# Earlier gate products, eight gather buffers and a shared final normalisation in a decoder block

### What is the reference?

```python
q = (hf @ w_query).reshape(T, PEER_HEADS, 2, PEER_HALF)
s = jnp.einsum('thpd,hpkd->thpk', q, sub_keys)
# top 16 of each half, then the 16 best of their 256 sums, per token and head
gate = jax.nn.softmax(best, axis=-1)
...
u = jnp.take(expert_u, ib, axis=0)              # 128 experts per token, of 16384
act = jnp.einsum('td,thkd->thk', hb, u)
wgt = gb * jax.nn.gelu(act, approximate=False)
vv = jnp.take(expert_v, ib, axis=0)
out = jnp.einsum('thk,thkd->td', wgt, vv)
...
return rmsnorm(x + out, g_final)
```

### Which lines change?

LEAD falls from 24 to 16, two plain units (TURN) follow the turning of the gates, and gate steps begin behind 18 units; 14 plain units instead of 8 follow the last step. The dots are spread over the units from 18 on. GpSimd issues at most one or two gathers a unit. The gathers of expert_v use eight buffers, four of them in the memory of x_high, which is no longer read then. All regions begin at a multiple of 512 bytes from the base, and two small tiles move so that the region behind the small ones begins at a multiple of 256. At the end the root takes both sums of squares as scale and bias, the gain is multiplied in ahead of time for the first half of a row, and each tile is scaled half by ScalarE and half by VectorE as soon as its last block is added.

```diff
@@ -58,12 +58,15 @@
 DENSE = DENSE_T * P
 SLOTS = PH * TOPK
 ROW_BUFS = 4
+VALUE_BUFS = 8
 
 
 STAGES = DENSE // STAGE_TOK
 STEPS = STAGE_TOK // WTOK
-LEAD = 24
-TRAIL = ETILES - LEAD - STEPS * STAGES
+LEAD = 16
+TURN = 2
+FIRST_STEP = LEAD + TURN
+TRAIL = ETILES - FIRST_STEP - STEPS * STAGES
 PIECES = 4
 N_SMALL, N_BIG = 4, 4
 N_UNITS = 1 + KT + 2 * KT + KT + HEADS * (2 * 2 + 4 + 4) + 4 * KT + ETILES + ETILES
@@ -123,7 +126,7 @@
 def dots_by(unit):
 
 
-    return min(SLOTS, max(0, unit - LEAD) * SLOTS // (ETILES - LEAD - 4))
+    return min(SLOTS, max(0, unit - FIRST_STEP) * SLOTS // (ETILES - FIRST_STEP - 4))
 
 
 def sums_by(unit):
@@ -140,7 +143,7 @@
 def program(nc, x, weights, g_mix, g_ffn, g_final, w_s_t, b_s, ln_g, ln_b, w_up, b_alpha, norm_g,
             keys_t, g_ffn_row, expert_u, expert_v, out):
     with ExitStack() as ctx:
-        place = [nc.sbuf_base + 31 & ~31]
+        place = [nc.sbuf_base + 511 & ~511]
 
         def at(name, shape, dtype, offset):
             return nc.alloc_sbuf_tensor_at(name, shape, dtype, offset=offset)
@@ -163,7 +166,7 @@
 
         region_b = room(32)
         xb = at("xb", [P, TT, D], F32, region_b)
-        small = room(2.15625)
+        small = room(1.75)
         region_c = room(0)
         end = nc.sbuf_top
 
@@ -201,8 +204,6 @@
         var = c("var", [P, TT])
         var_root = c("var_root", [P, TT])
         var_inv = c("var_inv", [P, TT])
-        bn = c("bn", [P, TT, NB, 6])
-        mean_var = c("mean_var", [P, TT, 2])
 
 
         c = Region(region_c, end)
@@ -218,6 +219,8 @@
         ws_stage = c("ws_stage", [P, P])
         sgu_act = c("sgu_act", [P, 2, T])
         sgu_sum = c("sgu_sum", [P, T])
+        bn = c("bn", [P, TT, NB, 6])
+        mean_var = c("mean_var", [P, TT, 2])
 
         c = Region(kept, end)
         k_inv = c("k_inv", [P, DT, T])
@@ -289,7 +292,8 @@
 
 
         fetched = [at(f"fetched{n}", [P, D], F32, where) for n, where in enumerate((
-            region_x + 24 * 1024, region_x + 56 * 1024, region_c + 24 * 1024, region_c + 32 * 1024))]
+            region_x + 24 * 1024, region_x + 56 * 1024, region_c + 24 * 1024, region_c + 32 * 1024,
+            region_x, region_x + 8 * 1024, region_x + 16 * 1024, region_x + 40 * 1024))]
         gffn_all = at("gffn_all", [P, D], F32, region_x + 56 * 1024)
 
         act_in = at("act_in", [P, 2, EG, DENSE], F32, region_b)
@@ -297,6 +301,7 @@
         a_high = [at(f"a_high{g}", [P, EG, DENSE], F32R, region_c + g * 12 * 1024) for g in range(2)]
         a_low = [at(f"a_low{g}", [P, EG, DENSE], F32R, region_c + g * 12 * 1024 + 6 * 1024) for g in range(2)]
         gfin = at("gfin", [P, D], F32, region_x + 32 * 1024)
+        junk = [at(f"junk{t}", [P, D], F32, region_x + (t * 8 if t < DENSE_T else 48) * 1024) for t in range(TT)]
 
         bank = [ctx.enter_context(nc.psum_tensor(f"bank{b}", [P, BW], F32)) for b in range(2)]
         twin = ctx.enter_context(nc.psum_tensor("twin", [P, 2 * BW], F32))
...
@@ -478,32 +485,45 @@
                 low_part(0)
 
 
-            fetches = Count()
-
-            def fetch(table, slot):
-
-                n = fetches.next()
-                if n > ROW_BUFS:
-                    pool.wait_ge(rows_used, n - ROW_BUFS)
-                b = (n - 1) % ROW_BUFS
+            def fetch_row(table, slot, b):
+
                 nc.gpsimd.indirect_dma_start(
                     fetched[b][:], None, table,
                     bass.IndirectOffsetOnAxis(slot_i[:, slot:slot + 1], 0)).then_inc(rows_in[b], 16)
 
+            def fetch_u(slot):
+
+                if slot >= ROW_BUFS:
+                    pool.wait_ge(rows_used, slot - ROW_BUFS + 1)
+                fetch_row(expert_u, slot, slot % ROW_BUFS)
+
+            def fetch_v(slot):
+
+                b = slot % VALUE_BUFS
+                if slot >= VALUE_BUFS:
+                    pool.wait_ge(rows_used, SLOTS + slot - VALUE_BUFS + 1)
+                elif b < ROW_BUFS:
+                    pool.wait_ge(rows_used, SLOTS - ROW_BUFS + b + 1)
+                else:
+                    pool.wait_ge(unit_done, AT["values"]["unit"])
+                fetch_row(expert_v, slot, b)
+
             fetched_u, fetched_v = 0, 0
             for n in range(ETILES):
                 low_part((n + 1) % 2)
-                if n == LEAD:
+                if n == LEAD + 1:
                     pool.wait_ge(listed_done, 1)
-                if n >= LEAD:
-                    while fetched_u < SLOTS and fetched_u < dots_by(n) + ROW_BUFS - 1:
-                        fetch(expert_u, fetched_u)
+                if n > LEAD:
+                    wanted = min(SLOTS, dots_by(n) + ROW_BUFS - 1, fetched_u + (1 if n < LEAD + 4 else 2))
+                    while fetched_u < wanted:
+                        fetch_u(fetched_u)
                         fetched_u += 1
             assert fetched_u == SLOTS
             for n in range(ETILES):
                 low_part((n + 1) % 2)
-                while fetched_v < SLOTS and fetched_v < sums_by(n) + ROW_BUFS - 1:
-                    fetch(expert_v, fetched_v)
+                wanted = min(SLOTS, sums_by(n) + VALUE_BUFS // 2, fetched_v + 2)
+                while fetched_v < wanted:
+                    fetch_v(fetched_v)
                     fetched_v += 1
             assert fetched_v == SLOTS
 
@@ -913,6 +933,7 @@
             for src, dst in ((4, idx1_t), (5, idx2_t), (6, gate_high)):
                 ins = nc.scalar.activation(dst[:], bank[src][:, 0:DENSE], ACT.Copy)
             ins.then_inc(slots_kept, 1)
+            pairs(TURN // 2, LEAD)
 
             kept_stages = [Count(), Count()]
 
...
@@ -962,16 +983,15 @@
 
 
             for n in range(TRAIL):
-                if n < PIECES // 2:
-                    keep_stage(STAGES - 1, 1, 2 * n)
-                    keep_stage(STAGES - 1, 1, 2 * n + 1)
-                if n == 3:
+                if n < PIECES:
+                    keep_stage(STAGES - 1, 1, n)
+                if n == TRAIL - 6:
                     for half in range(2):
                         act.wait_ge(stage_out[half], kept_stages[half].now())
                     load_pair(0, 0)
-                if n == 4:
+                if n == TRAIL - 5:
                     load_pair(1, 1)
-                if n == 6:
+                if n == TRAIL - 2:
                     product_high(0)
                 expert_unit(n % 2, ETILES - TRAIL + n)
 
@@ -989,14 +1009,14 @@
                 if n_high > 2:
                     high_part()
 
-            for j in range(2):
-                act.wait_ge(act_stored[j], stored[j].now())
             act.wait_ge(al_done, lows.next())
             load_pair(2, 0)
             n_groups = ETILES // EG
             high_part()
             act.wait_ge(rows_used, SLOTS)
             nc.scalar.activation(slot_act[:], slot_act[:], ACT.Gelu).then_inc(slot_act_done, 1)
+            for j in range(2):
+                act.wait_ge(act_stored[j], stored[j].now())
             product_high(1)
             for _ in range(2):
                 high_part()
@@ -1010,22 +1030,42 @@
                 value_group(i * 2 + 3, 1)
             value_group(n_groups - 4, 0)
             value_group(n_groups - 3, 1, load=False)
-            value_group(n_groups - 2, 0, load=False)
+
+            def last_squares(t, part, start, stop):
+
+                nc.scalar.activation(junk[t][:, start:stop], xa[:, t, start:stop], ACT.Square,
+                                     accum_out=squares[:, part, t:t + 1]).then_inc(sq_done, 1)
 
             def last_root(n, t):
+
                 act.wait_ge(ms_done, 4 + n)
-                nc.scalar.activation(norm_root[:, t:t + 1], norm_ms[:, t:t + 1],
-                                     ACT.Sqrt).then_inc(root_done, 1)
+                act.wait_ge(sq_done, 3 * TT + (2 if n == 0 else 2 + DENSE_T + n))
+                nc.scalar.activation(norm_root[:, t:t + 1], squares[:, 1, t:t + 1], ACT.Sqrt,
+                                     bias=norm_ms[:, t:t + 1], scale=1.0 / D).then_inc(root_done, 1)
+
+            def scale_first(n, t):
+
+                act.wait_ge(inv_done, n + 1)
+                nc.scalar.activation(xb[:, t, 0:D // 2], xb[:, t, 0:D // 2], ACT.Copy,
+                                     scale=norm_inv[:, t:t + 1]).then_inc(scaled, 1)
+
+            def store(n, t):
+
+                act.wait_ge(normed, 2 * TT * NB + n + 1)
+                act.wait_ge(scaled, n + 1)
+                act.dma_start(out[t * P:(t + 1) * P, :], xb[:, t, :]).then_inc(out_done, 16)
 
 
             sparse_t = DENSE_T
             act.wait_ge(sparse_done, 1)
-            square_sum(sparse_t, 0, 0, D - BW)
-            square_sum(sparse_t, 1, D - BW, D)
-            value_group(n_groups - 1, 1, prepare=False, load=False, n_high=2)
+            last_squares(sparse_t, 0, 0, D - BW)
+            last_squares(sparse_t, 1, D - BW, D)
+            value_group(n_groups - 2, 0, load=False)
             last_root(0, sparse_t)
```

(88 more changed lines are left out.)

### What did one profiled run look like?

One profiled execution on the slowest core, in us unless ns is written; L12 is line 12 of the kernel. 1 busy time (PEld: TensorE's weight loads), 2 busy tenths in 40 slices (PEclk: granted clock), 3 DMA queues, 4 the chain that ended last, 5 costly groups with the idle time before them and its releaser, 6 DMA issues.

```text
span 4322.6 us, 52587 instructions
## 1 busy us (share of the span) xinstructions
PE 4261.1 (99%) x20393; PEld 3663.5 (85%) x20393; DVE 2179.3 (50%) x3176; ACT 1184.2 (27%) x1012; POOL 2338.3 (54%) x705
## 2 busy tenths in 40 slices
PE   8999999999999999999999999999999999999997
PEld 7888888877787888878999999999997777777776
DVE  2010035111112022048937999999946666666663
ACT  4322221233233122132342222222222222222222
POOL 3444443333343434433556666666667777777773
PEclk9999999999999999999999999999999999999999
DMA  4233322222223333222336888898887777788772
GB/s 166 97 119 121 121 95 87 96 80 78 87 87 141 121 110 123 97 78 87 138 143 255 328 320 326 320 328 320 324 302 299 300 311 307 302 314 314 304 292 112
DMA packets 201736, 859.60 MB, mean 199 GB/s; under 512 B 16784, under 2 KB 98768, under 8 KB 111312
## 3 DMA queue, kind: packets, MB, share of 16 engines
q1 hardware_dynamic: 62928, 458.26, 28.9%
q0 software_dynamic: 36864, 268.45, 15.9%
q10 hardware_dynamic: 101888, 132.23, 8.6%
HBM read 795.96 MB, written 62.91 MB: 199 GB/s over the span
## 4 chain that ended last, share of the span: by engine, by line
PE 94%; POOL 2%; DVE 1%; ACT 1%; issue 1%; DMA 1%; ACTq 0%; SPq 0%; DVEq 0%; POOLq 0%
PE bank L1558 17%; PE bank L1560 17%; PE bank L1559 17%; PE bank L1582 8%; PE twin L1582 8%; PE twin L1846 4%; PE twin L1850 4%; PE twin L1848 4%; PE bank L1850 4%; PE bank L1846 4%; PE bank L1848 4%; POOL low L458 2%; PE twin L1817 1%; DVE wide L1458 1%; PE twin L1559 1%; PE twin L1560 1%
## 5 line engine op out<-in xcount | busy, mean ns | idle before, releaser
L458 POOL TENSOR_TENSOR low<-raw,high 128x2048 fp32r<-128x2048 f32 x432 | 2005.2, 4642 | 1753.4 <-ACT high L529 1752.4
L529 ACT ACTIVATE high<-raw 128x2048 fp32r<-128x2048 f32 x432 | 828.4, 1918 | 2682.1 <-PE bank L1560 1467.7
L1558 PE MATMUL bank<-x_high,high 128*128 128x384 f32 (+1 forms) x3680 | 1325.0, 360 | 6.9 <-POOL low L458 6.9
L1560 PE MATMUL bank<-x_high,low 128*128 128x384 f32 (+1 forms) x3680 | 1321.5, 359 | 0.0
L1559 PE MATMUL bank<-x_low,high 128*128 128x384 f32 (+1 forms) x3680 | 1321.1, 359 | 0.0
L1558 PEld LDWEIGHTS bank<-x_high,high 128*128 128x128 f32 x3680 | 691.7, 188 | 71.9 <-POOL low L458 5.1
L1560 PEld LDWEIGHTS bank<-x_high,low 128*128 128x128 f32 x3680 | 691.4, 188 | 64.3
L1559 PEld LDWEIGHTS bank<-x_low,high 128*128 128x128 f32 x3680 | 691.6, 188 | 63.1
L1422 DVE TENSOR_SCALAR rows<-iota,idx_t,gate_high 128x128 fp32r<-128x128 f32 x384 | 344.2, 896 | 0.1
L1846 PE MATMUL twin<-high,a_high 128*128 128x512 f32 x768 | 302.9, 394 | 5.3 <-POOL low L458 5.3
L1846 PE MATMUL bank<-high,a_high 128*128 128x512 f32 x768 | 302.8, 394 | 3.0 <-POOL low L458 3.0
(11 more groups left out here) (220 smaller groups left out, 4786.8 us busy)
## 6 DMA issues: line engine op xcount, KB each, us to landing
raw<-weights SPq DMA_DIRECT2D x433, 1024.0 KB, 4.8
act_dram<-act_out ACTq DMA_DIRECT2D x128, 192.0 KB, 3.6
retrieved_dram<-stage ACTq DMA_DIRECT2D x48, 512.0 KB, 6.6
act_in<-act_dram ACTq DMA_DIRECT2D x32, 768.0 KB, 7.7
gates_in<-retrieved_dram ACTq DMA_DIRECT2D x32, 768.0 KB, 9.1
gates_dram<-sgu_act ACTq DMA_DIRECT2D x32, 256.0 KB, 2.1
gate_in<-gates_dram ACTq DMA_DIRECT2D x32, 256.0 KB, 2.7
xa<-x SPq DMA_DIRECT2D x4, 1024.0 KB, 8.1
```

The source lines that it names most:

```text
L458: nc.gpsimd.tensor_tensor(low[:, slot, :], raw[:, slot, :], high[:, slot, :].bitcast(F32), ALU.subtract).then_inc(low_done, 1)
L529: nc.scalar.activation(high[:, slot, :], raw[:, slot, :], ACT.Copy).then_inc(high_done, 1)
L1558: nc.tensor.matmul(o, high[:, slot, w], x_high[:, 0:tiles, k, :], start=(k == 0), stop=False)
L1560: ins = nc.tensor.matmul(o, low[:, slot, w], x_high[:, 0:tiles, k, :], start=False, stop=(k == KT - 1))
```

### What were the times without the change?

| what | before |
|---|---|
| time, median of 3 runs | 4327.67 us (4323.64 to 4332.3) |
| time of the profiled execution | 4324.33 us |
| span of its trace | 4322.6 us |
| TensorE busy | 4261.1 us, 99% |
| VectorE, GpSimd, ScalarE busy | 50%, 54%, 27% |
| granted TensorE clock, mean | 0.996 |
| TensorE waits for low parts of GpSimd (L458): at L1558, and at L1846 | 6.9 us; 5.3 and 3.0 us |
| GpSimd's gathers (L489) wait for VectorE: dots, and sums | 103.0 us; 32.6 us |
| VectorE waits for the turned gates (L1403) | 96.2 us, once |

### What happened to the run time?

The edit saved 1.6% of the run time.

| | before | after |
|---|---|---|
| time, median | 4326.52 us (4323.64 to 4332.3, 4 runs) | 4257.73 us (4256.84 to 4259.21, 4 runs) |
| span of the profiled execution | 4322.6 us | 4256.7 us |
| up to the first matmul of the value stage | 3209.9 us | 3200.0 us |
| value stage, from its first matmul's start to its last one's | 1087.0 us | 1044.3 us |
| from there to the end | 25.7 us | 12.4 us |

The ratio is 0.984, with a 95% interval of 0.9823 to 0.9857. The kernel is faster by 69 us, twice what was forecast. Of the 65.9 us by which the two spans differ, 9.9 come from ahead of the value stage, 42.7 from it and 13.3 from the end.

A forecast was written before the change was run, and what follows sets the result against it. TensorE was taken to bound the kernel, busy nearly all the span, so only its stalls and the tail could be won. Gains of 9 + 5.5 + 7 + 14 = 35.5 us gave 4292 us, range 4278 to 4309.

The forecast's parts named there:

- The moved regions: Tiles placed elsewhere in memory by the change: no price found in the profile rows, so their effect was set to zero.
- Value stage, low parts held up by gathers: TensorE idles 3.5 and 3.6 us behind low parts; eight buffers end GpSimd's waits for VectorE: minus 7 us.
- Gate steps: Stage of gate products: dots spread over 106 units instead of 100 give TensorE roughly 0.1 us x 96, some 9 us.
- Entry to the gate steps: TensorE idles 3.0 and 3.0 us around unit 24; issuing one gather a unit, with more slack, saves 5 to 6 us.
- End: After the last matmul: two tiles scaled while TensorE works, the last in about 5 us, same store: minus 14 us.
- The way to a slower kernel: Gate stage: moved tiles make VectorE's row products 0.05 us dearer each, 38 us more, near 4330 us; slower given 0.04.

### Why was the prediction wrong?

The forecast was 4292 us; 4257.73 was measured. The main cause of the outcome, the largest part of it and the one that was left out, is where the operands of the value stage's matmuls begin. In the kernel before, the tiles that hold the gated activations, the weights of the value stage, began at 32 modulo 128 bytes, and each of the stage's 4608 matmuls took 233.3 ns from start to start; the change puts them at a multiple of 128, and each takes 226.7 ns. With only these tiles displaced again in the new kernel (and two gather buffers and the slot lists moved by 64 bytes to make room) it took 4288.49 us, 30.8 us more; with the alignment alone the old kernel took 4299.79 us instead of 4326.07.

- **The moved regions, set to zero because no row had a price for them.** This is the step that failed. The price was 30.6 us in the value stage. A hint of it stood in the trace before: 512-wide matmuls came every 227 ns in the units of the first stages and every 233 ns in the value stage, at the same granted clock, and in that stage just as much behind its last gather as before it. The recorded lengths (389 to 397 against 394 to 397 ns) hide it, and the engine counts as fully busy in both.
- **Value stage, low parts held up by gathers, forecast 7 us.** The wait was right, the size too small: 12.1 us. The forecast took it from idle time, and idle time begins only where a modelled matmul end is past. A matmul is recorded with some 395 ns but the next could start after 233, so each of the 14 waits loses about 160 ns in that count, and the next distance is some 100 ns longer too; idle time shows 8.3 us, the starts 12.0 before and none after. That eight buffers would end GpSimd's waits for VectorE held for the sums, from 32.6 us to none. But buffers, order and pacing of the gathers were changed together, and no run took them apart.
- **Gate steps, forecast 9 us.** This step failed. It read VectorE's 400 busy us of 400 as the limit of the stage, and hoped that fewer dot products a step would free TensorE. A step with its expert unit takes 8.82 us before and 8.80 after, 2 us over 96 steps, and those come with the moved regions: with the alignment alone the old kernel's step already took 8.80. Fewer dots gave nothing. TensorE runs through, with no place to be saved: in the kernel after, the last two matmuls of a unit, its gate products and the first two of the next one stand so in the timeline (start, length, engine, line, operation),

```profile
2704.25 0.33 PE L1613 MATMUL bank<-x_low,high 128*128 128x384 f32 x1
2704.42 0.33 PE L1614 MATMUL bank<-x_high,low 128*128 128x384 f32 x1
2704.59 0.64 PE L1873 MATMUL twin<-rows,hit 128*128 128x256 f32 x4
2705.07 0.34 PE L1612 MATMUL bank<-x_high,high 128*128 128x384 f32 x1
2705.24 0.34 PE L1613 MATMUL bank<-x_low,high 128*128 128x384 f32 x1
```

  that is 0.17 us a matmul and 0.48 us for the four gate products. From all starts it is 48 x 0.1735 + 0.47 = 8.80, all of the step. The forecast had 8.22 us for a plain unit of 48 matmuls instead of 8.33, as it divided by 216 records of a short window, of which 13 are shorter matmuls (nine transposes, four gate products). Nor did its own sum close: 8.81 less 8.67 is 0.14 us a step, 13 us and not 9. And VectorE's busy time is partly waiting, as the same steps show:

```profile
2698.07 4.63 POOL L465 TENSOR_TENSOR low<-raw,high 128x2048 fp32r<-128x2048 f32 x1 [3.09 <-ACT high L549]
2699.56 3.22 DVE L1459 TENSOR_SCALAR rows<-iota,idx_t,gate_high 128x128 fp32r<-128x128 f32 x1
2702.70 0.33 DVE L1459 TENSOR_SCALAR rows<-iota,idx_t,gate_low 128x128 fp32r<-128x128 f32 x1
...
2702.96 0.34 DVE L1459 TENSOR_SCALAR rows<-iota,idx_t,gate_high 128x128 fp32r<-128x128 f32 x1
```

  The first row of this step is recorded with 3.22 us and the others with 0.33 to 0.43; it ends at 2702.78, 0.08 us behind GpSimd's low part. In 94 of the 96 steps the first row is drawn out like this, up to 0.08 to 0.10 us behind the end of a low part. The Trainium skill, "SBUF — State Buffer", section "Who interferes with whom", says that VectorE and GpSimd share one pair of ports, for which VectorE's instructions in a two-port mode contend, tensor_scalar among those that can enter one, and that the engine that has the pair holds it for its whole instruction while the other is blocked. The trace agrees, with 2.9 us of waiting inside that record. The mean of the rows with gate_high rose from 896 to 945 ns, which fits a VectorE that only waits longer when it has fewer dots to take.
- **Entry to the gate steps, forecast 5 to 6 us.** Right in kind, too small. In the kernel before, GpSimd waited for the list of rows to gather until 2294.84 us, issued three gathers, and only then made the low part for which TensorE waited (start, length, engine, line, operation):

```profile
2297.51 0.94 POOL L489 DMA_INDIRECT fetched<-expert_u,slot_i  x1 [0.30 <-issue]
2298.47 4.51 POOL L458 TENSOR_TENSOR low<-raw,high 128x2048 fp32r<-128x2048 f32 x1
```

  The second gate step so began 16.33 us behind the first instead of 8.82, where it is 8.80 after; that is 7.5 us, and 1.4 more were lost ahead of the first step. Only 5.0 of the 7.5 are waiting. Behind the wait TensorE ran at the lower of its two clock levels, 1.2 GHz, as the window there shows (its length; busy us and instructions of TensorE, its weight loads, VectorE, ScalarE and GpSimd; granted clock, here 0.52; DMA share; GB/s):

```profile
2303.00:2308.20 5.20, 5.16 (x16) 5.16 (x17) 5.20 (x4) 0.00 (x0) 5.03 (x2) 0.52 1.01 380
```

  There 14 matmuls started 320 ns apart instead of 174, 2.0 us that count as busy and that a forecast from idle time leaves out. Up to the value stage 9.9 us were gained in all: these 8.9, some 2 in the steady steps and 0.4 in the units outside them, less 1.3 lost ahead of the expert units.
- **End, forecast 14 us.** The size was right, 13.3 us, but not its parts. One tile of 128 tokens, not two, is scaled while TensorE still works: the scaling of the next starts 0.35 us behind the start of the last matmul. So the last scaling ends 8.2 us behind that start, not about 5, and 11.0 us are won up to there. The last store, which was to stay the same, is 2.2 us shorter.
- **The way to a slower kernel**, dearer row products of VectorE through the moved tiles, did not come: the steady step did not get longer.

Without the 30.6 us of the operands' place, the terms measured make about 35 us, and the new kernel with the displaced tiles, at 4288.49 us, lies within 4 us of the forecast. That is luck: the gate steps were put too high, the entry and the low parts too low, and these misses cancel.

That the place of the operands sets the price is shown; what stays open is the mechanism behind it: why 512-wide matmuls pay about 6.6 ns when either operand begins off a multiple of 128 bytes, not twice that when both do, and why 384-wide ones pay nothing for displaced weights. Of offsets only 32 and 64 modulo 128 were tried, and 64 for the weights alone.

### What carries over to other kernels?

Compare the distance of starts of matmuls of one shape across the stages: here a stage whose 512-wide matmuls were 3% slower at the same clock had a cause that no idle time showed. Where a tile feeds TensorE, look at its first byte in a partition: here it made 30.6 us, and small tiles of 2208 bytes in all ahead of a region had displaced everything behind them. A VectorE that is busy all the time is the limit only if the engine that needs it is seen to wait; look for records of one instruction that are long once in a step. Where a stall is removed, count with it the matmuls that ran at the lower clock behind it.

### What did the runs show of the hardware?

- A 512-wide float32r matmul had a pitch (distance of starts) of 226.7 to 227.0 ns with both operands at a multiple of 128 bytes, and 232.4 to 233.3 ns with one or both at 32 or 64 modulo 128, at a granted clock of 1.00. The Trainium skill, "TensorE: Matmul & The Clock Gate", section "Wait — 56ns, not 53.3ns?", gives 215.7 ns from start to start for 512 columns at 2.4 GHz; no two of these matmuls here started less than 223 ns apart, and the measurement decides for this kernel.
- A multiple of 64 bytes was not enough for the weights: 233.3 ns. A common base at a multiple of 512 was not needed: with both operands at 128 modulo 512 the pitch was 226.9 to 227.0 ns in the kernel before.
- The 384-wide matmuls kept a pitch of 173.5 ns with their weights at 32 modulo 128; a displaced moving operand was not tried with them.
- Weight loads in the value stage are recorded with 188 ns in both kernels, so their records do not show the difference.
- Behind a wait of 5.0 us TensorE's granted clock was 0.52 over the next 5.2 us, and 384-wide matmuls started 320 ns apart instead of 174.
- A tensor_scalar of VectorE of 128x128, otherwise recorded with 0.33 to 0.43 us, took up to the end of GpSimd's running tensor_tensor, 3.22 us in the step shown.
